# Reordered loads, position rows made on chip, the sample's routing separated from the prompt's, and a two-pass first expert

## The edit

- The tokens are loaded first, and identity, position rows and small vectors are issued from ScalarE's queue. The position rows come as 8 and 64 rows and are spread to 128 partitions by matmuls.
- The modulation chunks come in the order 0, 2, 1, 3, and chunks 1 and 3 lie in two extra places of the ring. The chunk of the q and k weights is loaded in two halves. The sample's q and k products are done first over the first half of the contraction, with products of modulation chunks 1 and 3 between them, then over the second half; the prompt's follow after the sample's.
- The product of the shift with the router weights is computed once for the sample and once for the prompt and no longer for each token tile.
- The last loop ends with the sample's logits. The sample's softmax and top-k run on VectorE while TensorE does the prompt tile's output product, modulation products 10 and 11 and the rows of gate 2.
- Expert 0 stands outside the loop. Over its first six chunks it takes the rounds that hold the sample's rows first (rounds 0 and 2), with the prompt's routing between the chunks, and then reads the same six chunks again for round 1, which holds the prompt's columns; the slots are released in this second pass. The first loads of expert weights are issued after the last tile's attention output, and modulation chunk 11 is loaded among them.

```diff
+SAMPLE_FIRST = [[(0, 0), (0, 1), (1, 0), (1, 1)], [(0, 2), (1, 2), (2, 2), (3, 2)], [(2, 0), (2, 1), (3, 0), (3, 1)]]
...
+EXTRA = ("first", "second")
+TRUNK_CHUNKS = [(ADA[0], 0), (ADA[2], 1), (("in", COL_QK), 2), (ADA[1], "first"), (ADA[3], "second"), (ADA[4], 0), (("in", COL_V), 1),
+                (ADA[5], 2), (("in", COL_G), 0), (ADA[6], 1), (("in", COL_U), 2), (ADA[7], 0), (("in", COL_SV), 1), (ADA[8], 2),
+                (ADA[9], 0), (("out", 0), 1), (("out", 512), 2), (ADA[10], 0), (ADA[11], 1)]
...
+EXPERT_SLOT = [3, 4, 5, 2, 0, 1]
...
+        extra = {"first": ring[:, up + 4096:up + 8192], "second": ring[:, up + 8192:up + 12288]}
+        pos_r = ring[0:SAMPLE // GRID_W, up:up + 512]
+        pos_c = ring[0:GRID_W, up + 512:up + 1024]
...
+            for t in range(ST):
+                sp.dma_start(x[:, t, :], sample_x[:, t, :]).then_inc(x_loaded[t], 16)
+            sp.dma_start(x[:, ST, :], prompt_x).then_inc(x_loaded[ST], 16)
...
+            for n, ((name, col), slot) in enumerate(TRUNK_CHUNKS[:-1]):
+                if (name, col) == ("in", COL_QK):
+                    sp.dma_start(qk_slot[:, 0:4, :], qk_first).then_inc(qk_first_loaded, 16)
+                    continue
+                if n == 5:
+                    sp.dma_start(qk_slot[:, 4:8, :], qk_second).then_inc(slot_loaded[2], 16)
+                if slot not in EXTRA and chunk_before(slot, n) is not None:
+                    wait_trunk_chunk_read(sp, chunk_before(slot, n))
...
+                if slot in EXTRA:
+                    sp.dma_start(extra[slot].rearrange("p (k n) -> p k n", k=KT), src).then_inc(extra_loaded[slot], 16)
+                else:
+                    sp.dma_start(chunk(slot).rearrange("p (k n) -> p k n", k=KT), src).then_inc(slot_loaded[slot], 16)
...
-            wait_filled(sp, JOB["mT", TILES - 1, 1])
+            wait_filled(sp, JOB["o", TILES - 1])
             sp.wait_ge(o_ready, TILES)
             for m in range(RING):
+                if m == 3:
+                    wait_trunk_chunk_read(sp, CHUNK_OF["out", 0])
+                    sp.dma_start(chunk(CHUNK_SLOT[CHUNK_OF[ADA[11]]]).rearrange("p (k n) -> p k n", k=KT), ada_k[:, :, 5632:6144])\
+                        .then_inc(slot_loaded[CHUNK_SLOT[CHUNK_OF[ADA[11]]]], 16)
                 if m >= 3:
-                    wait_trunk_chunk_read(sp, {3: 16, 4: 17, 5: 18}[m])
...
-            rows = pos_row.rearrange("(t h) n -> h t n", h=2)
-            for half in range(2):
-                pool.dma_start(pos_r[64 * half:64 * half + 64, :, :], rows[half:half + 1].to_broadcast([64, ST, 512]))\
-                    .then_inc(pos_loaded, 16)
-            pool.dma_start(pos_c, pos_col).then_inc(pos_loaded, 16)
...
+            pool.wait_ge(mod_ready, 2)
...
+            for t in range(ST):
+                save_rows(t)
+            wait_filled(pool, JOB["slotsS",])
             nc.gpsimd.memset(xe[:, :, SLOTS:PADDED], 0.0).then_inc(xe_zeroed, 1)
+            pool.wait_ge(xn2_saved, 16 * ST)
+            pool.wait_ge(slots_ready, 1)
+            pool.indirect_dma_start(out=xe_rows[0:CAP_S, :], out_offset=None, in_=xn2_dram[0:SAMPLE, :],
+                                    in_offset=bass.IndirectOffsetOnAxis(ap=slot_first_s[0:CAP_S, 0:1], axis=0)).then_inc(gathered, 16)
...
-            gather(0)
-            wait_filled(pool, JOB["X", 1])
+            pool.wait_ge(slots_ready, 2)
+            pool.indirect_dma_start(out=xe_rows_p, out_offset=None, in_=xn2_dram,
+                                    in_offset=bass.IndirectOffsetOnAxis(ap=slot_first_p[0:CAP_P, 0:1], axis=0)).then_inc(gathered_p, 16)
...
+            pe.wait_ge(pos_loaded, 32)
+            n = JOB["posC",]
+            for half in range(2):
+                mm = nc.tensor.matmul(bank(n)[GRID_W * half:GRID_W * (half + 1), :], ident[0:GRID_W, 0:GRID_W], pos_c, start=True, stop=True)
+            filled(mm, n)
+            for t in range(ST):
+                n = JOB["posR", t]
+                for half in range(2):
+                    row = ident[0:SAMPLE // GRID_W, 2 * t + half:2 * t + half + 1].to_broadcast([SAMPLE // GRID_W, GRID_W])
+                    mm = nc.tensor.matmul(bank(n)[GRID_W * half:GRID_W * (half + 1), :], row, pos_r, start=True, stop=True)
+                filled(mm, n)
...
-            ada_product(2)
-            ada_turn(1)
-
...
+            for kt in range(KT):
+                n = JOB["xT", kt]
+                wait_bank_free(pe, n)
+                for t in range(ST):
+                    mm = nc.tensor.transpose(bank(n)[:, t * P:(t + 1) * P], xn[:, t, kt * P:(kt + 1) * P], ident)
+                filled(mm, n)
...
+            ada_product(2)
+            ada_turn(0)
+            ada_turn(2)
...
+            def wait_modulated(kt):
+                pe.wait_ge(hs_dve if kt % 2 else hs_act, kt // 2 + 1)
+
+            def qk_sample(m, kt):
+                return nc.tensor.matmul(bank(JOB["qkS", m]), w[:, kt, m * P:(m + 1) * P], hT[:, kt, 0:SAMPLE],
+                                        start=(kt == 0), stop=(kt == KT - 1))
+
+            w = chunk(CHUNK_SLOT[CHUNK_OF["in", COL_QK]]).rearrange("p (k n) -> p k n", k=KT)
+            pe.wait_ge(qk_first_loaded, 16)
+            for kt in range(4):
+                wait_modulated(kt)
+                for m in range(4):
+                    if kt == 0:
+                        wait_bank_free(pe, JOB["qkS", m])
+                    qk_sample(m, kt)
+                    if (kt, m) == (1, 3):
+                        ada_product(1)
+                    if (kt, m) == (2, 3):
+                        ada_turn(1)
+                    if (kt, m) == (3, 0):
+                        ada_product(3)
+            ada_turn(3)
+            wait_trunk_chunk(pe, CHUNK_OF["in", COL_QK])
+            for kt in range(4, KT):
+                wait_modulated(kt)
...
+                for kt in range(4, KT):
+                    mm = qk_sample(m, kt)
+                filled(mm, JOB["qkS", m])
+            pe.wait_ge(hp_dve, 2)
+            pe.wait_ge(hp_act, 2)
+            n = JOB["qkP",]
+            wait_bank_free(pe, n)
+            for m in range(4):
                 for kt in range(KT):
-                    mm = nc.tensor.matmul(bank(n), w[:, kt, m * P:(m + 1) * P], hT[:, kt, 0:SAMPLE],
+                    mm = nc.tensor.matmul(bank(n)[:, m * P:(m + 1) * P], w[:, kt, m * P:(m + 1) * P], hT[:, kt, SAMPLE:TOK],
                                           start=(kt == 0), stop=(kt == KT - 1))
...
+            filled(mm, n)
...
-                for kt in range(KT):
-                    nc.tensor.matmul(bank(n)[:, 0:EXPERTS], mod[:, SHIFT2 + kt, w:w + 1].to_broadcast([P, P]), router[:, kt, :],
-                                     start=(kt == 0), stop=False)
...
+            def route_bias():
+
+                n = JOB["bias",]
+                wait_bank_free(pe, n)
+                for w in range(2):
+                    for kt in range(KT):
+                        mm = nc.tensor.matmul(bank(n)[:, w * EXPERTS:(w + 1) * EXPERTS], mod[:, SHIFT2 + kt, w:w + 1].to_broadcast([P, P]),
+                                              router[:, kt, :], start=(kt == 0), stop=(kt == KT - 1))
+                filled(mm, n)
+
+            for t in range(TILES + 1):
...
+                if t == 2:
+                    pe.wait_ge(mod_summed, 8)
+                    pe.wait_ge(router_loaded, 16)
+                    route_bias()
...
+            gla_out(ST)
+            route_turn(ST - 1)
+            route(ST - 1)
+            mix_turn(ST)
             pe.wait_ge(probs_ready, 1)
...
-            n = JOB["pP",]
+            mix_out(ST, 0)
+            mix_out(ST, 1)
+            ada_product(10)
+            ada_product(11)
+            ada_turn(10)
+            ada_turn(11)
+            pe.wait_ge(top_rows_ready, 1)
+            n = JOB["slotsS",]
...
+            filled(nc.tensor.transpose(bank(n)[:, 0:EXPERTS], top_rows[:, 0, :], ident[0:EXPERTS, 0:EXPERTS]), n)
+            pe.wait_ge(mod_summed, 12)
+            gate_rows("g2", GATE2)
...
+                for j in range(4):
+                    kt = 4 * half + j
+                    mm = nc.tensor.transpose(bank(n)[:, j * CAP_S:(j + 1) * CAP_S], xe_rows[0:CAP_S, kt * P:(kt + 1) * P],
+                                             ident[0:CAP_S, 0:CAP_S])
+                filled(mm, n)
+            route_turn(ST)
...
+                wait_stored(pe, JOB["XS", half])
...
+            def prompt_probs():
+                pe.wait_ge(probs_ready, 2)
...
+            def all_slots():
+                pe.wait_ge(top_rows_ready, 2)
...
+            def prompt_rows():
+                pe.wait_ge(gathered_p, 16)
...
+                if first:
+                    behind = {(0, 0): lambda: route(ST), (0, 1): prompt_probs, (1, 1): all_slots, (2, 1): prompt_rows}
+                    for k2 in range(KT // 2 - 1):
+                        for which in range(2):
+                            w = up_chunk(which, k2)
```

(157 more changed lines are left out.)

380 lines of the change are left out of this document (192 added, 188 removed).

## What the kernel has to compute

```python
def trunk_layer(x, mod, s0_f, s0_b, ...):
    shift1, scale1, gate1, shift2, scale2, gate2 = jnp.split(mod[:, None, :].astype(x.dtype), 6, axis=-1)
    h = rmsnorm(x, norm1_w) * (1.0 + scale1) + shift1
    p = jnp.matmul(h, w_in)
    ...
    x = x + gate1 * jnp.matmul(jnp.concatenate([o, s], axis=-1), w_out)
    h2 = rmsnorm(x, norm2_w) * (1.0 + scale2) + shift2
    x = x + gate2 * ec_moe(h2, router_w, w1, w3, w2)
    return x, s_f, s_b
def ec_moe(x, router_w, w1, w3, w2):
    N = b * T
    probs = jax.nn.softmax(jnp.matmul(xf, router_w), axis=-1)
    cap = EC_CAPACITY_FACTOR * N // N_EXPERTS      # 64 slots for the sample, 16 for the prompt
    gates, idx = lax.top_k(probs.T, cap)
    xe = xf[idx]
    h = jax.nn.silu(jnp.einsum('ecd,edf->ecf', xe, w1)) * jnp.einsum('ecd,edf->ecf', xe, w3)
    ye = jnp.einsum('ecf,efd->ecd', h, w2) * gates[..., None]
    out = jnp.zeros_like(xf).at[idx.reshape(-1)].add(ye.reshape(-1, D))
# mod = silu(c) @ ada_w + ada_b for the sample, with c_ctx for the prompt
# xs = x_sample + grid_sincos(...)
```

## The kernel as it stood

| | |
|---|---|
| median of 3 runs | 1484.79 us (1481.59 to 1484.82) |
| the profiled execution's own time | 1493.86 us |
| its span | 1492.0 us |
| TensorE matmuls busy | 1410.9 us (95%) |
| VectorE busy | 293.6 us (20%) |
| ScalarE busy | 204.6 us (14%) |
| mean granted clock of TensorE | 0.972 of full |
| moved by DMA | 470.65 MB, mean 315 GB/s |

### One profiled run, no edit

The page is one execution under the profiler, slowest core; times in us unless marked ns, Lnnn a source line. Parts: engine busy times, 40 slices in busy tenths (PEclk is TensorE's granted clock), DMA queues, the critical chain, the costliest instruction groups (busy, mean ns, idle before and its releaser), DMA issues.

```text
span 1492.0 us, 24950 instructions
## 1 busy us (share of the span) xinstructions
PE 1410.9 (95%) x11170; PEld 529.2 (35%) x11170; DVE 293.6 (20%) x627; ACT 204.6 (14%) x363; POOL 56.6 (4%) x67
## 2 busy tenths in 40 slices
PE   2899999999919999999999999999999999999996
PEld 0544544565602333333333333333333333333331
DVE  2126044442260101112011111201111020111203
ACT  2253414111200110101001010100101010010102
POOL 3000000000000000000000000000000000000000
PEclk9999999988859999999999999999999999999998
DMA  9533323311918999999999999999999999999994
GB/s 324 215 113 113 120 91 118 137 57 58 366 32 331 369 406 404 392 411 396 402 393 405 403 395 409 392 396 405 399 405 395 408 389 402 405 394 410 407 398 155
DMA packets 98169, 470.65 MB, mean 315 GB/s; under 512 B 4742, under 2 KB 6619, under 8 KB 65371
## 3 DMA queue, kind: packets, MB, share of 16 engines
q1 hardware_dynamic: 92016, 451.46, 76.1%
q0 software_dynamic: 5552, 18.48, 4.4%
q10 hardware_dynamic: 570, 0.27, 0.1%
HBM read 456.83 MB, written 13.37 MB: 315 GB/s over the span
## 4 chain that ended last, share of the span: by engine, by line
PE 92%; DMA 3%; DVE 2%; ACT 1%; issue 0%; SPq 0%; POOLq 0%; POOL 0%; DVEq 0%; ACTq 0%
PE psum L903 44%; PE psum L928 15%; PE psum L611 9%; PE psum L938 7%; PE psum L801 5%; DMA ring<-in_ada_w_dram 3%; PE psum L917 2%; PE psum L665 2%; PE psum L592 1%; PE psum L829 1%; PE psum L775 1%; PE psum L779 1%; PE psum L882 1%; PE psum L824 1%; PE psum L667 0%
## 5 line engine op out<-in xcount | busy, mean ns | idle before, releaser
L903 PE MATMUL psum<-ring,both 128*32 128x512 f32 x6144 | 667.2, 594 | 2.2 <-DVE both L1505 2.2
L903 PEld LDWEIGHTS psum<-ring,both 128*32 128x32 f32 x6144 | 197.7, 110 | 456.5 <-issue 456.5
L928 PE MATMUL psum<-ring,both 128*32 128x512 f32 x2048 | 232.2, 594 | 0.0
L1556 DVE TENSOR_TENSOR both<-both,psum 128x512 f32<-128x512 f32 x48 | 33.0, 688 | 616.6 <-PE psum L903 616.6
L1188 ACT ACTIVATE both<-psum 128x512 f32<-128x512 f32 x48 | 28.7, 597 | 863.0 <-PE psum L903 863.0
L611 PE MATMUL psum<-ring,feat 128*128 128x512 f32 x320 | 138.3, 593 | 0.0
L938 PE MATMUL psum<-ring,both 128*32 128x512 f32 x1024 | 121.6, 592 | 0.0
L928 PEld LDWEIGHTS psum<-ring,both 128*32 128x32 f32 x2048 | 63.3, 110 | 138.2 <-issue 136.9
L611 PEld LDWEIGHTS psum<-ring,feat 128*128 128x128 f32 x320 | 60.5, 190 | 76.4 <-issue 76.3
L801 PE MATMUL psum<-ring,both 128*128 128x512 f32 x160 | 76.1, 631 | 0.0
L938 PEld LDWEIGHTS psum<-ring,both 128*32 128x32 f32 x1024 | 33.3, 110 | 76.6 <-issue 76.6
(11 more groups left out here) (201 smaller groups left out, 655.5 us busy)
## 6 DMA issues: line engine op xcount, KB each, us to landing
ring<-in_exp_w_dram SPq DMA_DIRECT2D x192, 2048.0 KB, 11.8
ring<-in_ada_w_dram SPq DMA_DIRECT2D x12, 2048.0 KB, 12.2
ring<-in_w_in_dram SPq DMA_DIRECT2D x5, 2048.0 KB, 13.2
ring<-in_w_out_dram SPq DMA_DIRECT2D x2, 2048.0 KB, 14.7
acc_dram<-x POOLq DMA_DIRECT2D x5, 512.0 KB, 2.9
xn_dram<-feat POOLq DMA_DIRECT2D x5, 512.0 KB, 2.9
x<-acc_dram SPq DMA_DIRECT2D x5, 512.0 KB, 15.7
out_dram<-feat SPq DMA_DIRECT2D x5, 512.0 KB, 2.7
```

Of the source, the lines that this page charges most:

```text
L903: mm = nc.tensor.matmul(role_bank(role)[i * PART:(i + 1) * PART, :], xe[:, kt, part * PART:(part + 1) * PART], w[:, kt % 2, f4 * 512:(f4 + ...
L928: m0 = nc.tensor.matmul(role_bank("Y_0")[at:at + PART, :], h[:, ft, part * PART:(part + 1) * PART], w[:, f, half * 512:(half + 1) * 512], ...
L1556: role_stored(nc.vector.tensor_tensor(h_rows[:, r, :], silu_h[:, r % 2, :], role_bank(f"R3_{r}"), ALU.mult), f"R3_{r}")
```

## Timing with the edit

Run time went down by 1.1%.

The changed kernel takes 1470.29 us (median of 4 runs, 1469.68 to 1470.82) against 1484.8 us before, a ratio of 0.9892 with a 95% interval of 0.9847 to 0.9937: faster by 14.5 us. The forecast was 1450 us, from 1437 to 1465, so the gain was less than half of what was expected.

The account below looks back on a forecast made before the run. TensorE was taken to bound the kernel, so gains come only where it stands still or works for nothing. Terms 14 + 21 + 2 + 5 − 7 = 35 us off gave 1450 us, between 1437 and 1465 us.

Parts of the forecast that it names:

- The start: Kernel start: half the sample's q and k work runs while other chunks land, so these products end some 14 us earlier.
- The routing: Routing before the experts: 21 us from the gap and 2 us from the clock; shift products, forecast separately, give 5 us.
- the gap: From 410 to 444 us: moved work covers the sample's top-k, about 10 us of waiting is left, giving 21 us.
- the clock: In the routing, TensorE's clock has less time to fall, giving 2 us more.
- shift products: Shift times router weights: five passes cost 9.3 us, two remain, so 5 us go.
- the price of the cover: Beside the sample's top-k: about 20 us of prompt, modulation and gate work, moved from elsewhere, covers it.
- Expert 0: Expert 0 frees its first slot only after some 22 us; load waits and extra steps together cost 7 us.
- Waits for loads: In experts 0 and 1: the loads' lead is spent, so waits of about 5 us.
- the transposes and prompt steps: Between expert 0's chunks: extra transposes and prompt steps cost 2 us.
- The loads after that keep pace: After the waits in experts 0 and 1, expert loads keep pace as before.
- The way to a slower kernel that the forecast named: Loads run below 390 GB/s, each of 15 later experts takes 2.5 us longer, about 1490 us; chance of slower 0.03.

## Review

### Why the prediction was only partly right

The change made the kernel 14.5 us faster (ratio 0.9892, interval 0.9847 to 0.9937); 35 us had been forecast. The main cause of the gain is that VectorE's top-k no longer stands alone: TensorE works on the prompt tile beside the sample's top-k, and on expert 0 beside the prompt's. With a wait put in so that nothing ran beside the sample's top-k, the kernel took 1488.45 us, 18.2 us more than the changed kernel and as long as before; with the prompt's routing put ahead of expert 0 it took 1483.37 us, 13.1 us more. Both overlaps are needed: the loss of either takes nearly all of the gain.

The stages, in us, from traces. The kernel before is shown by a second execution (1480.2 us of span, 2.7 us below the median), as the one that the forecast used took 9.1 us more than the median, with stretches at half clock that the second does not hold.

| from, to | before | changed | with products 10, 11 put back | without position rows |
|---|---|---|---|---|
| start to the first product of v | 96.7 | 93.3 | 93.3 | 82.1 |
| to expert 0's first product | 335.3 | 319.2 | 308.7 | 319.9 |
| to expert 0's first down product | 44.2 | 51.4 | 51.7 | 51.5 |
| to the end | 1004.0 | 1004.0 | 1003.9 | 1003.9 |
| span | 1480.2 | 1467.9 | 1457.6 | 1457.4 |

**The start: 14 us forecast, 3.4 us measured (wrong).** The step that failed is that half of the q and k work would run while chunks still land. It needs the normed tokens, and the forecast never followed their path. The position rows sit in it: their columns land at 8.7 us, TensorE spreads them until 17.7 us, VectorE adds from 18.2 us, and the first turns (transposes of tokens on TensorE) begin at 30.3 us.

Part of this is order and not work: VectorE's first instruction copies the small vectors, whose product stands on TensorE behind all position matmuls (17.60 us), while the first tile's rows were ready near 12.4 us, by an estimate of the columns' end at 10.6 us and a quarter of the 7.09 us that follow. Another order was not tried. The q and k products began 9.5 us earlier than before (41.07 against 50.58 us), but they now hold two modulation products with their turns (5 us) and a wait of 2.4 us, so they ended only 1.8 us earlier. TensorE waited for none of the first four modulation chunks any more, so the q and k work had no such wait left to fill. With the position rows left out, these products began at 29.80 us and the products of v at 82.1 us, 14.6 us earlier than in the kernel before: about the gain that was forecast, taken back by the rows. The kernel before was not run without its rows, so how much of the 14.6 us the new order alone would give is not shown.

Making the rows on chip was not worse than loading them: with the rows loaded in broadcast form the kernel took 1471.44 us, because the last of them landed only at 16.4 us; from the first add to the first turn both kernels then took 12.1 us. The Trainium skill, in "DMA: Bandwidth & Descriptors", section "Issuing engines are not separate DMA queues", says that transfers interleave on the same 16 DMA engines whichever engine started them. The run agrees: with these rows issued from 1.34 us on from GpSimd's queue, TensorE's wait for the first modulation chunk, which SyncE's queue issues, ended at 22.1 us; with the rows left out it ended at 15.6 us.

**The routing: 28 us forecast (21 for the gap, 2 for the clock, 5 for shift products), 16.1 us measured (mis-sized).** The overlap itself came as forecast: the 21.3 us wait went. The step that failed is the price of the cover: about 20 us of work was moved beside the top-k as if its leaving saved its whole time where it had stood. Modulation products 10 and 11 (5.1 us with their turns) had stood where TensorE waits for VectorE's masks. With them gone, TensorE waited there for 5.4 us, ran the next products at half clock (0.58 granted from 262 to 270 us, 0.82 from 283 to 300 us), and did the 5 us of work later, where it was more than the top-k needed: VectorE had the top-k at 394.2 us, and TensorE came to its result at 399.5 us. With the two put back beside the attention the kernel took 1462.74 us, 7.5 us less by the medians, and the stage took 308.7 us: 26.6 us less than before, close to the 28.

Of the 10.5 us by which this stage is shorter than in the changed kernel, 5.1 us lie ahead of the prompt tile's output product and 5.3 us between it and the slots, the first use of the top-k. The clock beside the top-k rose as forecast, from 0.50 in the gap before to 0.86, but in the attention it fell. The Trainium skill, in "TensorE: Matmul & The Clock Gate", Part 1, says "the default state is throttled, and activity releases the throttle". The trace agrees for the 8 us right behind this wait: granted 1.00 with the wait filled and 0.58 with it open. For the fall from 283 us on, where TensorE was busy for 17.00 of 17 us, the cause is not shown; it too was gone in the one trace with the wait filled. Within this stage the shift products fell from 9.3 to 4.5 us, as forecast.

**Expert 0: 7 us of loss forecast, 7.2 us measured (right in sum, by luck).** Up to its first down product it takes 51.4 in place of 44.2 us. Waits for loads were forecast at 5 us and came to 1.5 us; the transposes and prompt steps, put at 2 us, cost more: 3.4 us are the prompt's products between the chunks, and the waits for ScalarE and for VectorE there are 1.1 and 0.8 us.

**The loads after that keep pace (right).** From the first down product to the end both kernels take 1004.0 us, although a load lands 14.4 us after issue in place of 11.8. The way to a slower kernel that the forecast named did not open.

The forecast's sum of 35 is 14 + 28 − 7; the traces give 3.4 + 16.1 − 7.2 = 12.3 us, and the medians 14.5 us, as the trace of before lies 2.7 us below its median and that of the changed kernel 0.6 us.

### What to carry to other kernels

Work moved to fill a wait is worth only what it cost where it stood: look first whether the engine there was itself waiting, since a filled wait opens again behind the work that leaves. When loads are reordered so that a stage can start early, follow every input of that stage through each engine to its first product, small ones too, and not only the big weights. And compare a trace with the median of its kernel before stages are read from it: here one execution took 11.8 us of span more than the next, with the same instructions, much of it at half clock.

### What was not expected of the hardware

- The position matmuls, the first work of TensorE, took 1056 ns each (median) for 512 columns, where later matmuls of 512 columns take 592 to 594 ns. The clock column shows 1.00 for the stretch up to 19 us. In the run with a wait put in ahead of the prompt tile's output product, matmuls of 512 columns took 1061 ns (median) where the column shows 0.50, so at the start the duration and not the column tells the clock.
- The same kernel, without any wait on TensorE from 320 to 360 us, was granted 0.66 and 0.79 of its clock there in one execution and 1.00 in another. What TensorE ran there was the attention's and router's products of 128 and 16 columns between output products; what tips the clock in one run and not in the other was not tried.
- When the last of the small vectors landed hung on what was loaded beside them: at 14.5 us with position rows loaded in broadcast form, and at 9.3 us with no position rows loaded.
